# A decoder trunk on eight cores: value stores moved to GpSimd and ScalarE, more query staging tiles, output weights in pieces, sample steps of two channel blocks

## The edit

Four parts. (1) The stores of values to `v_tm` are issued by ScalarE right behind each eviction, those to `vscr` by GpSimd right behind each cast; SyncE keeps the key stores. (2) The query staging has six tiles up to the last twelve pairs and four after that; the second key load of attention is issued behind the first query loads and waits for the two new tiles' stores. (3) The output weights `o_w` are loaded in eight pieces, the first earlier in attention and one every 10 value sets. (4) The sample attention has 16 steps `j` of two channel blocks each, placed at the output blocks `SJ_AT` = 1, 2, 4, 6, 8, 9, 11, ..., 27, and none is left for the tail.

```diff
-NSU = 32
+NSJ = 16
+SJ_AT = [1 + 7 * j_ // 4 for j_ in range(NSJ)]
+def qst_use(i):
+    return (i % 6, i // 6) if i < 2 * NQ1 else (i % 4, NQ1 // 3 + (i - 2 * NQ1) // 4)
...
 def pool_kv_vb(e, vi):
...
         e.tensor_copy(out=mk(vo, ...), in_=mk(vi_, ...)).then_inc(g_vb, 1)
+        lo, nt, hb = KV_V[vi]
+        e.wait_ge(g_vb, vi + 1)
+        vs = k_vst[vi % 4][0:nt]
+        e.dma_start(out=vscr_rows(lo, nt, hb), in_=mk(vs, [vs.ap[0], (1, 768)])).then_inc(d_vscr[vi % 4], 16)
...
 def sp_kv(e):
         for r in range(16):
-            v = KV_R[r]
-            sp_kv_vout(e, v[0])
...
             sp_kv_kout(e, 2 * r)
-            sp_kv_vout(e, v[1])
             sp_kv_kout(e, 2 * r + 1)
             sp_kv_kscr(e, 2 * r)
-            sp_kv_vscr(e, v[0])
             sp_kv_kscr(e, 2 * r + 1)
-            sp_kv_vscr(e, v[1])
-            for vi in v[2:]:
-                sp_kv_vout(e, vi)
-                sp_kv_vscr(e, vi)
...
 def act_kv_vo(e, vi):
...
         e.activation(out=k_vo[vi % 4][0:nt], in_=psF[0:nt, KVB[vi], :], func=AF.Identity).then_inc(a_vo, 1)
+        e.wait_ge(a_vo, vi + 1)
+        e.dma_start(out=v_tm[lo:lo + nt, hb * 512:hb * 512 + 512], in_=k_vo[vi % 4][0:nt]).then_inc(d_vout[vi % 4], 16)
...
 def pool_q_pair(e, p):
-            if i >= 4:
-                e.wait_ge(d_qst[i % 4], 16 * (i // 4))
+            b, n = qst_use(i)
+            if n > 0:
+                e.wait_ge(qst_sem[b][0], qst_sem[b][1] + 16 * n)
...
 def pool_att(e):
-        e.wait_ge(p_vv, NSET // 2 + 30)
-        e.dma_start(out=o_w, in_=w_ob_d).then_inc(d_ccw, 16)
-        for u in range(NSU):
-            pool_smp(e, u)
+        for k in range(KC):
+            e.wait_ge(p_vv, NSET // 2 + 8 + 10 * k)
+            e.dma_start(out=o_w[:, k], in_=w_ob_d[:, k]).then_inc(d_ccw, 16)
+        for j in range(NSJ):
+            pool_smp(e, j)
...
 def act_att_first(e):
         dma_kload(e, 0)
-        dma_kload(e, 1)
...
+        for s, n in qst_sem[4:]:
+            e.wait_ge(s, n + 16 * 12)
+        dma_kload(e, 1)
...
 def pe_out(e):
             else:
-                pe_smp(e, 32)
-                pe_smp(e, 33)
-                pe_smp(e, 34)
-                pe_smp(e, 35)
-                e.wait_ge(v_co, 2 * NSU)
+                e.wait_ge(v_co, 2 * NSJ)
...
 def pe_smp(e, q):
-        if 2 <= q < NSU + 2:
-            pe_smp_s(e, q - 2)
-        if q >= 4:
-            pe_smp_v(e, q - 4)
+        if q in SJ_AT:
+            pe_smp_s(e, SJ_AT.index(q))
+        if q - 2 in SJ_AT:
+            pe_smp_v(e, SJ_AT.index(q - 2))
```

More of the change, by code:

```diff
@@ L336, in build_program @@
     d_kout = [sem("d_kout%d" % i) for i in range(4)]
-    d_kscr = [sem("d_kscr0"), sem("d_kscr1")]
+    d_kqscr = [sem("d_kqscr0"), sem("d_kqscr1")]
     d_vout = [sem("d_vout%d" % i) for i in range(4)]
@@ L533, in build_program @@
     k_st = [at("k_st%d" % i, 85696 + i * 1024 if i < 2 else 104256 + (i - 2) * 1024, [128, 512], BF16) for i in range(NKST)]
-    ks_sem = [(d_kscr[0], 0), (d_kscr[1], 0), (d_xks[0], 16), (d_xks[1], 16), (d_xks[2], 48)]
+    ks_sem = [(d_kqscr[0], 0), (d_kqscr[1], 0), (d_xks[0], 16), (d_xks[1], 16), (d_xks[2], 48)]
     cs0 = at("cs0", 129664, [128, 2, 1024], F32)
@@ L541, in build_program @@
     q_s = [at("q_s%d" % i, 70144 + i * 4096, [128, 2, 512], F32) for i in range(3)]
-    q_st = [at("q_st%d" % i, (82432, 83456, 92800, 93824)[i], [128, 512], BF16) for i in range(4)]
+    q_st = [at("q_st%d" % i, (82432, 83456, 92800, 93824, 127616, 128640)[i], [128, 512], BF16) for i in range(6)]
+    qst_sem = [(s_, 0) for s_ in d_qst] + [(d_kqscr[0], 112), (d_kqscr[1], 112)]
     q_xb = at("q_xb", 94848, [128, 384], BF16)
@@ L564, in build_program @@
     c_vn = at("c_vn", 111232, [16, KC, 128], BF16)
[L565 to L568, removed]
+    c_P = [at("c_P%d" % i, 127616 + i * 1536, [128, 384], F32) for i in range(2)]
+    c_pg = [at("c_pg%d" % i, 130688 + i * 256, [128, 2, 8, 8], BF16) for i in range(2)]
+    c_ps = at("c_ps", 131200, [128, 128], F32)
+    c_rd = at("c_rd", 69120, [128, 16], F32)
     o_w = at("o_w", 94848, [128, KC, 1024], BF16)
@@ L2240, in sp_kv_kscr @@
         e.dma_start(out=bass.AP(kscr.tensor, int(kscr.offset) + row, [[64 * T, 4], [T, 32], [1, 512]]), in_=k_st[i % NKST]).then_inc(ks_sem[i % NKST][0], 16)
[L2242 to L2251, removed]
     def k_hv(lo, n):
@@ L2434, in pool_q_pair @@
             e.wait_ge((v_qt1, v_qt2)[s], p + 1)
-            if i >= 4:
-                e.wait_ge(d_qst[i % 4], 16 * (i // 4))
-            e.tensor_tensor(out=q_st[i % 4], in0=q_s[i % 3][:, 0, :], in1=q_s[i % 3][:, 1, :], op=(ALU.subtract, ALU.add)[s]).then_inc(g_qo, 1)
+            b, n = qst_use(i)
+            if n > 0:
+                e.wait_ge(qst_sem[b][0], qst_sem[b][1] + 16 * n)
+            e.tensor_tensor(out=q_st[b], in0=q_s[i % 3][:, 0, :], in1=q_s[i % 3][:, 1, :], op=(ALU.subtract, ALU.add)[s]).then_inc(g_qo, 1)
     def qscr_rows(i):
@@ L2455, in sp_q_store @@
             e.wait_ge(g_qo, i + 1)
-            e.dma_start(out=qscr_rows(i), in_=q_st[i % 4]).then_inc(d_qst[i % 4], 16)
+            b, n = qst_use(i)
+            e.dma_start(out=qscr_rows(i), in_=q_st[b]).then_inc(qst_sem[b][0], 16)
     def pe_q(e):
@@ L2640, in pool_att @@
         e.wait_ge(d_ccw, 16 + 512)
-        e.wait_ge(p_vv, NSET // 2 + 30)
-        e.dma_start(out=o_w, in_=w_ob_d).then_inc(d_ccw, 16)
-        for u in range(NSU):
-            pool_smp(e, u)
-            if u in (24, 26):
-                pool_wup(e, 3, 0, (u - 24) // 2)
+        for k in range(KC):
[3 more added lines that the diff above has]
+            pool_smp(e, j)
+            if j in (12, 13):
+                pool_wup(e, 3, 0, j - 12)
     def pool_precast(e, i):
@@ L2652, in pool_precast, with pool_smp @@
         e.dma_start(out=dst[s, q], in_=src[s, q, :, 0:1792]).then_inc(d_ccw, 16)
[L2654 to L2660, removed]
-        e.tensor_tensor(out=tmp, in0=grp[0], in1=grp[1], op=ALU.add).then_inc(g_cg, 1)
[L2662 to L2665, removed]
+    def pool_smp(e, j):
+        P = c_P[j % 2]
+        e.wait_ge(v_cm, j + 1)
+        if j > 0:
+            e.wait_ge(g_cg, 2 * j)
+        grp = [mk(P[:, 4 * g:4 * g + 1], [P.ap[0], (12, 32), (1, 4)]) for g in range(3)]
+        tmp = split_last(c_ps, 32, 4)
+        e.tensor_tensor(out=tmp, in0=grp[0], in1=grp[1], op=ALU.add).then_inc(g_cg, 1)
+        e.wait_ge(g_cg, 2 * j + 1)
+        if j >= 2:
+            e.wait_ge(p_co, j - 1)
+        pg = c_pg[j % 2]
+        e.tensor_tensor(out=mk(pg, [pg.ap[0], (4, 32), (1, 4)]), in0=tmp, in1=grp[2], op=ALU.add).then_inc(g_cg, 1)
     def dma_kload(e, pi):
@@ L2705, in sp_smp @@
         for j in range(4, 16):
-            e.wait_ge(p_co, 2 * (j - 3))
+            e.wait_ge(p_co, j - 3)
             sp_smp_load(e, j)
@@ L2729, in sp_att @@
             if nx in (30, 46):
-                for i in range(4):
-                    e.wait_ge(d_qst[i], 16 * (18 if nx == 30 else 24))
+                for i, (s, n) in enumerate(qst_sem):
+                    e.wait_ge(s, n + 16 * (18 if nx == 46 and i < 4 else 12))
             if nx < NSTEP:
@@ L2874, in act_att_first @@
         e.wait_ge(p_qp, 1 + NQ0 + 6)
-        for i in range(4):
-            e.wait_ge(d_qst[i], 16 * 12)
+        for s, n in qst_sem:
+            e.wait_ge(s, n + 16 * 8)
         for b in range(2):
@@ L3003, in dve_att_n, with pe_smp_s @@
             e.tensor_tensor(out=oT23[num, :, c, :], in0=psF[num, b - 1:b + 1, :], in1=t_nf2[num], op=ALU.mult).then_inc(v_nm, 2)
[L3007 to L3010, removed]
+    def pe_smp_s(e, j):
+        s = j // 4
+        if j == 0:
             e.wait_ge(v_qs, 18)
[L3012 to L3037, removed]
-            e.wait_ge(d_cinvn, 16 + 32)
[L3039 to L3048, removed]
-        m.then_inc(p_co, 1)
@@ L3051, in dve_smp_o @@
[L3051 to L3058, removed]
+        e.wait_ge(d_ck[j % NCB], 32 * (j // NCB + 1))
+        if j > 0:
+            e.wait_ge(a_cp, j)
+        for i in range(2):
+            c = 2 * (j % 4) + i
+            q = qbd[:, c, s, :]
+            o = i * 192
+            for tile in range(7):
+                e.matmul(psF[:, 6, o + tile * 24:o + tile * 24 + 24], lhsT=c_kt[j % NCB][:, i, tile * 128:(tile + 1) * 128], rhs=q, start=True, stop=True)
+            m = e.matmul(psF[0:16, 6, o + 168:o + 192], lhsT=ks_all[:, c, :], rhs=q, start=True, stop=True)
@@ new lines, in pe_smp_s, with act_smp, dve_smp_m @@
+        m.then_inc(p_cs, 1)
+    def act_smp(e, j):
+        e.wait_ge(p_cs, j + 1)
+        if j >= 2:
+            e.wait_ge(g_cg, 2 * j - 2)
+        e.activation(out=c_P[j % 2], in_=psF[:, 6, 0:384], func=AF.Exp, scale=0.125).then_inc(a_cp, 1)
+    def dve_smp_m(e, j):
+        s = j // 4
+        P = split_last(c_P[j % 2], 2, 192)
+        m = masks_b[:, s * 192:(s + 1) * 192]
+        e.wait_ge(a_cp, j + 1)
+        e.tensor_tensor(out=P, in0=P, in1=mk(m, [m.ap[0], (0, 2), (1, 192)]), op=ALU.min).then_inc(v_cm, 1)
```

(46 more changed lines are left out.)

## The program it belongs to

```python
for l in range(DEPTH):                                   # DEPTH = 2
    if l == N_A_LAYERS:                                  # before the second layer: the key/value stage
        k_rows, v_rows = jnp.split(modulate(x, kv_shift, kv_scale) @ p['w_kv'], 2, axis=-1)
        k_rows = rope(k_rows.reshape(B, T, DIL_HEADS, DIL_HD), positions)
        v_rows = v_rows.reshape(B, T, DIL_HEADS, DIL_HD)
...
    y = swiglu(modulate(x, sh1, sc1), p['w_ffn1_up'][l], p['w_ffn1_down'][l])
    x = post_norm(x, FFN_RES * y, g1, p['ln_g'][l, 0], p['ln_b'][l, 0])
    h = modulate(x, sh2, sc2)
    if l < N_A_LAYERS:
        y, s_new = gla_mixer(h, ...)
    else:
        y = dilated_mixer(h, positions, k_ctx, v_ctx, ...)   # q = rope(h @ w_q), 3 groups of windows, @ w_out
    x = post_norm(x, y, g2, ...)
    y = swiglu(modulate(x, sh3, sc3), p['w_ffn2_up'][l], p['w_ffn2_down'][l])
    x = post_norm(x, FFN_RES * y, g3, ...)
# outputs: y, the GLA states, and k_rows and v_rows themselves
```

## The kernel as it stood

| | before |
|---|---|
| time, median of 3 runs | 3191.57 us |
| time of the profiled execution | 3194.57 us |
| its span on the slowest core (core 4) | 3192.0 us |
| spans of the 8 cores | 3167.4 to 3192.0 us |
| PE (TensorE matmul) busy | 2849.6 us, 89% |
| DVE (VectorE) busy | 1364.7 us, 43% |
| ACT (ScalarE) busy | 1176.0 us, 37% |
| POOL (GpSimd) busy | 484.2 us, 15% |
| DMA bytes | 363.42 MB |

### One profiled run, no edit

The page is one execution under the profiler, slowest core; times in us unless marked ns, Lnnn a source line. Parts: engine busy times, 40 slices in busy tenths (PEclk is TensorE's granted clock), DMA queues, the critical chain, the costliest instruction groups (busy, mean ns, idle before and its releaser), DMA issues.

```text
span 3192.0 us, 55481 instructions; the slowest of 8 cores (3167.4 to 3192.0 us)
## 1 busy us (share of the span) xinstructions
PE 2849.6 (89%) x19332; PEld 1604.6 (50%) x19524; DVE 1364.7 (43%) x2469; ACT 1176.0 (37%) x1921; POOL 484.2 (15%) x654
## 2 busy tenths in 40 slices
PE   3999999899969999998669999988887787999997
PEld 1445665344434446663224456644566644444664
DVE  0123424566553235236211252367676556314426
ACT  1222322655553215216422133122468755322313
POOL 0011100011121111103311001036420022000000
PEclk9999999999969999999979999999999898999998
DMA  7767876456546867747559569554458733444661
GB/s 131 136 118 119 140 124 101 53 80 75 85 86 123 147 112 129 144 65 181 163 120 136 89 97 136 85 117 105 125 133 197 184 116 82 77 74 76 129 113 54
DMA packets 213692, 363.42 MB, mean 114 GB/s; under 512 B 78816, under 2 KB 139648, under 8 KB 213168
## 3 DMA queue, kind: packets, MB, share of 16 engines
q0 software_dynamic: 82256, 236.75, 46.7%
q1 hardware_dynamic: 126816, 120.63, 12.9%
q10 hardware_dynamic: 4352, 2.49, 0.3%
HBM read 545.44 MB, written 65.78 MB: 191 GB/s over the span
## 4 chain that ended last, share of the span: by engine, by line
PE 72%; DMA 6%; issue 6%; DVE 5%; ACT 5%; SPq 5%; POOL 1%; DVEq 0%; ACTq 0%; POOLq 0%
PE psF L958 19%; PE psF L963 18%; PE psF L990 17%; PE psF L2493 3%; PE psF L1012 2%; PE psF L1585 2%; DMA f_wup<-w_up 1%; DMA qscr<-q_st 1%; SPq L2240 1%; PE psF L1513 1%; DMA x<-xin 1%; SPq L2245 1%; PE psF L1404 1%; PE psF L3089 1%; PE psF L2829 1%
## 5 line engine op out<-in xcount | busy, mean ns | idle before, releaser
L958 PE MATMUL psF<-f_h,f_wup 128*128 128x347 bf16 (+2 forms) x3481 | 692.6, 340 | 36.9 <-DMA f_wup<-w_up 10.5
L963 PE MATMUL psF<-f_h,f_wup 128*128 128x512 bf16 (+2 forms) x3494 | 689.0, 339 | 18.4 <-DVE f_g L1173 17.1
L1173 DVE TENSOR_TENSOR f_g<-psF,f_sa 128x512 bf16<-128x512 f32 (+2 forms) x440 | 258.9, 589 | 918.6 <-PE psF L963 856.2
L990 PE MATMUL psF<-f_g,f_wdn 128*128 128x512 bf16 (+2 forms) x2962 | 538.5, 343 | 10.0 <-DVE f_g L1173 7.7
L1107 ACT ACTIVATE f_sa<-psF 128x512 f32<-128x512 f32 (+2 forms) x440 | 225.5, 513 | 844.5 <-PE psF L958 821.1
L958 PEld LDWEIGHTS psF<-f_h,f_wup 128*128 128x128 bf16 x3520 | 340.1, 98 | 307.6 <-issue 51.4
L963 PEld LDWEIGHTS psF<-f_h,f_wup 128*128 128x128 bf16 x3520 | 345.5, 98 | 291.7 <-issue 24.1
L990 PEld LDWEIGHTS psF<-f_g,f_wdn 128*128 128x128 bf16 x2992 | 290.9, 98 | 251.9 <-issue 11.9
L671 DVE SCALAR_TENSOR_TENSOR x<-psF,mods,x 128x512 f32<-128x512 f32 (+2 forms) x160 | 103.0, 644 | 378.0 <-PE psF L990 344.5
L647 ACT ACTIVATE f_zq<-x 128x512 f32<-128x512 f32 (+2 forms) x140 | 76.7, 548 | 445.2 <-DVE x L671 371.8
L878 POOL DMA_DIRECT2D f_wup<-w_up x176 | 94.0, 535 | 801.8 <-PE psF L963 746.7
(11 more groups left out here) (309 smaller groups left out, 3342.2 us busy)
## 6 DMA issues: line engine op xcount, KB each, us to landing
f_wup<-w_up POOLq DMA_DIRECT2D x176, 512.0 KB, 7.8
f_wdn<-w_dn POOLq DMA_DIRECT2D x64, 704.0 KB, 7.8
ada_w<-w_ada POOLq DMA_DIRECT2D x64, 512.0 KB, 6.1
qscr<-q_st SPq DMA_DIRECT2D x96, 128.0 KB
x<-xin SPq DMA_DIRECT2D x4, 2048.0 KB
g_w<-w_in_v POOLq DMA_DIRECT2D x8, 1024.0 KB, 12.4
g_w<-w_in_r POOLq DMA_DIRECT2D x8, 1024.0 KB, 11.0
g_w<-w_outa POOLq DMA_DIRECT2D x8, 1024.0 KB, 10.9
```

The costliest lines, as they stand in the source:

```text
L958: m = e.matmul(pa, lhsT=wt[:, 0, k, :], rhs=f_h[:, k, lo - h0:lo - h0 + n], start=(k == 0), stop=(k == KC - 1))
L963: m = e.matmul(pu, lhsT=wt[:, 1, k, :], rhs=f_h[:, k, lo - h0:lo - h0 + n], start=(k == 0), stop=(k == KC - 1))
L990: m = e.matmul(Y, lhsT=f_wdn[w % 2][:, kk, :], rhs=f_g[:, kk, lo - h0:lo - h0 + n], start=(kk == 0), stop=(kk == NJ - 1))
L1173: e.tensor_tensor(out=f_g[:, j, lo - h0:lo - h0 + n], in0=bank(2 + u % 2, n), in1=f_sa[u % 2][:, 0:n], op=ALU.mult).then_inc(v_g, 1)
```

## Timing with the edit

The kernel now needs 1.4% less time.

The kernel after takes 3149.97 us, the median of 4 runs (3145.52 to 3157.86), against 3194.65 us for the kernel before (median of 4 runs, 3185.74 to 3204.51): ratio 0.9857, 95% interval 0.9833 to 0.9882, so 44.7 us less. (In some executions the cores of one die, or of both, run slower at a lower granted clock; the ratios here leave those out.) The profiled execution has its slowest core at 3156.0 us, and the other seven lie between 3126.3 and 3146.5 us.

A forecast was written before the change was run, and what follows sets the result against it. TensorE was taken to wait in the key/value stage on SyncE's one queue of stores. Sum: 3191.6 - 41 (key/value stage) - 5 (output stage) + 2 (second key load) = 3148 us, 8 times in 10 between 3122 and 3177.

The forecast's parts named there:

- one queue: Key/value stage: SyncE's issues at four lines hold 56.2%, 135 us, of the 240 us chain, so TensorE waits.
- The size of that term: Key/value stage and next FFN's start: of TensorE's waits of 36.1 + 8.4 + 17.1 = 61.6 us, two thirds, 41 us, return.
- the missing third: Key/value stage: not all 61.6 us return; vscr and k_fm transfers, 36 us of the chain, must fit a shorter time.
- the price of an issue: Key/value stage: value stores, 28.1% or 67 us of the chain in SyncE's issues, leave SyncE.
- The strongest way to slower: Key/value stage: ScalarE held 39 us by its 34 store issues, chain some 15 us longer, about 3207 us; slower overall: 0.06.
- The output product: Output stage: TensorE waits 10.8 us for sample-step exponentials; half as many, larger steps without serial tail give perhaps 5 us.
- The start of attention: Second key load of attention waits for four more stores' worth of tiles: at most a few us, counted as 2 us lost.
- The second half of attention: Output weights loaded in eight pieces move load time only: 0 us.

## Review

### Why the prediction was right, with the steps that were off

**The cause: vscr left SyncE's queue.** The prediction said that one queue, in which the stores of values stand with the stores of keys, makes TensorE wait in the key/value stage. It is so, and it is nearly all vscr, the bf16 values for the scratch: with the vscr stores alone issued by GpSimd the kernel took 0.9877 of its time (39 us less), with those to the output v_tm alone issued by ScalarE 0.9977 (7 us less); the whole change took 0.9857 (44.7 us less). Half of the gain of the vscr stores in the stage, 19 us, is in its rounds; the other half, 17 us, is at its end, where the next FFN's VectorE product waits for the last vscr store: after the whole change it starts 14 to 20 us after the last value product instead of 34 to 36. The waits for vscr were not by themselves the limit in the rounds: with eight tiles `k_vst` and every store on SyncE they were gone, and the stage was only 3.6 us shorter. What is not shown is whether issuing vscr earlier in SyncE's own order would have done as much.

**The size of that term.** I had said two thirds of TensorE's 61.6 us of waits, 41 us. The two stretches became 36.4 us shorter after (40.0 us with both stores moved and nothing else), and the waits fell from 61.6 to 24.9 us. Close, but two thirds was a choice that no row gave, so that it came so close is luck. The reason given for the missing third, that the same bytes must move in a shorter time, agrees with the trace: k_fm's median time to landing rose from 8.0 to 12.5 us, and its transfers are now 28.2% of the chain of waits.

**The step that failed: the price of an issue.** The prediction put 67 us of SyncE's time on the value stores and treated it as work that goes away. It does not. SyncE's issues took 159.5 us for 133 stores before, and 130.0 us for the 65 that are left; one issue of a store to k_fm, the keys' output, rose from 0.69 to 1.78 us in the median. With v_tm moved, whose issues held the larger share of the two in the chain of waits (16.1% against 12.0%), only 7 us came back; with v_tm's stores cut to an eighth and every issue kept, 22 us. The share of an issue line in the chain was no measure of what the line costs; it reads better as a sign of how full the queue was.

**ScalarE and GpSimd.** The strongest way to slower was that ScalarE would spend 39 us on its 34 issues. They took 12.9 us in all, at most 1.54 us (after, core 5; ns, least/median/most):

```profile
L2351 ACTq DMA_DIRECT2D v_tm<-k_vo x34: 328/338/1538, 1460.0 to 1600.1; - x34
```

GpSimd's took 23.5 us, 0.69 us each, where it had waited 79.7 us for vscr before. The Trainium skill, DMA: Bandwidth & Descriptors, "Issuing engines are not separate DMA queues", says that DMAs of all issuing engines run on the same 16 DMA engines, and that issuing from several engines only saves the time to start the DMA, usually small beside the transfer. The first half agrees with the 22 against 7 us of the shortened and the moved v_tm. The second does not hold in this stage: moving the issue of vscr took 39 us off, while SyncE's issues still filled 142.6 us of the stage (core 3) instead of 159.5 (core 4).

**The output product.** For half as many, larger sample steps and no serial tail I had said 5 us. TensorE's waits there, before (core 4, 2560 to 2760 us) and after (core 5, 2525 to 2720 us):

```profile
PE psF L3019 <- ACT c_P L3026: 10.8, 4, 4.1
...
PE psF L624 <- ACT o_z L706: 4.2, 4, 1.1
...
PE psF L621 <- ACT o_z L706: 3.5, 7, 1.0
...
PE psF L3046 <- DVE oTs L3061: 2.9, 3, 1.3
...
PE psF L623 <- ACT o_z L706: 2.3, 1, 2.3
```

```profile
PE psF L632 <- ACT o_z L715: 8.4, 6, 2.3
...
PE psF L630 <- ACT o_z L715: 6.2, 5, 3.4
...
PE psF L3022 <- ACT c_P L3030: 2.6, 2, 2.2
```

The wait for exponentials fell from 10.8 to 2.6 us, as forecast. But TensorE now waits longer for ScalarE's `o_z`: 14.6 us instead of 10.3 (with 0.3 us at L3089). The longest of these waits, 3.4 us, stands right behind the first products of the sample columns, where it was 1.0 us before. That fits a serial tail of sample steps that had hidden the end of ScalarE's work on the last tile. The four tiles are 6.8 us shorter, the rest 3.8 us longer, so 3.0 us net.

**The start of attention.** For the second key load, which now waits for more query stores, I had said 2 us lost; it is 2.3 us. The waits before (core 4, 2203 to 2420 us) and after (core 5, 2180 to 2400 us):

```profile
PE psF L2493 <- DVE q_s L2572: 8.6, 8, 2.2
...
PE psF L2812 <- POOL t_qz L2634: 5.6, 1, 5.6
PE psF L2829 <- ACT t_P L2914: 4.7, 11, 0.7
```

```profile
ACT t_P L2916 <- DMA qscr<-q_st: 69.9, 1, 69.9
...
PE psF L2829 <- ACT t_P L2916: 15.4, 13, 9.8
...
PE psF L2491 <- DVE q_s L2570: 4.9, 7, 1.9
...
PE psF L2812 <- POOL t_qz L2632: 1.5, 1, 1.5
```

ScalarE now stands in its own stream until the stores of the two new query tiles have landed, only to issue the second key load, and its first exponential comes 9.8 us late for TensorE. Shorter waits for q_s and t_qz, 7.8 us together, take much of it back.

**The second half of attention** I had given 0; it is 4.1 us shorter (4.7 us with everything but the value stores changed). TensorE's wait there for the loads of values, t_vb, is 2.7 to 7.5 us after (cores 0, 2, 5 and 6) against 10.1 to 13.8 us before (cores 0, 2, 4 and 6). The load of output weights in pieces, instead of one of 16 KB a partition, is the part of the change that touches what else is in flight then; it was not run alone, so that it is the cause stays argued. The value stores are not: with them alone moved this half was 134.2 us against 135.0 before.

The forecast of 3148 us came 2 us from the median partly because errors cancelled: 5 us too much in the key/value stage and 2 us too much in the output product, against the 4 us not seen in the second half of attention; and the slowest core, by which the time goes, gained 44.7 us where the mean over the cores gained 41.2.

### What to carry to other kernels

Where one engine issues stores for several producers in order, look for the store whose landing frees the tile that the pace hangs on, and try that one first in a queue of its own, right behind its producer. Here it was told by who waits for it (79.7 us for vscr, 14.6 us for v_tm), not by the issue line with the larger share of the chain. That wait is no forecast of the gain: more staging tiles took it away and left the stage nearly as long, as GpSimd then waited 81.3 us for the key stores of the same queue. And before an ordered stream of a busy engine gets one more wait, as ScalarE's at the start of attention, ask what stands behind it.

### What the runs showed of the hardware

- SyncE's time in issues over this stage lay between 128 and 163 us on the slowest core of eight traces: with 133 stores 159.5 us before, 162.3 with everything but the value stores changed, 158.9 with eight tiles and 140.5 with short v_tm stores; with 99 stores 159.4 with v_tm moved and 142.6 with vscr moved; with 65 stores 128.7 with both moved and 130.0 after. So an issue takes no fixed time. Stores per round times median time to landing, over the mean length of a round, is 8 x 8.2 / 10.4 = 6.3 before, 8 x 7.1 / 9.4 = 6.0 with short v_tm stores, 6 x 9.0 / 9.2 = 5.9 with vscr moved, 6 x 9.7 / 10.0 = 5.8 with v_tm moved and 4 x 12.8 / 9.1 = 5.6 with both moved. This is an estimate from the landings of k_fm and v_tm on SyncE's queue, as the traces have none for kscr and vscr there; it would fit a queue that holds about six stores, whatever their size, which no run here tested.
- Why six stores a round run in 9.2 us with vscr gone and in 10.0 us with the larger v_tm gone stays open.
- A v_tm store issued by ScalarE landed in 5.6 us in the median, in the run where it alone was moved, against 8.7 us from SyncE's queue before. The last vscr store took 14.9 to 17.4 us from issue to VectorE's start at the end of SyncE's queue, and 8.6 to 13.6 us on GpSimd's after the change.
- The granted clock of TensorE was 0.68 in the 37 us at the end of the stage before (core 4), in which it was busy for 11.46 us, and 0.89 in the 16 us that answer to them after (core 5). What the clock costs lies behind the waits: before, in the 2 us behind the wait of 17.1 us, it was 0.50 of full speed, the lower level of 1.2 GHz, and eight products took 0.58 to 0.63 us each instead of 0.38, and started 0.42 us apart instead of 0.22. In the mean over the eight cores 43.8 such slow products (over 0.48 us) stand between the first and the last value product before and 32.9 after, and 19.0 and 13.5 in the 60 us behind. At 0.21 us each that is an estimated 3.4 us of the 36.4.

```profile
1609.00:1646.00 37.00, 11.46 (x43) 4.50 (x43) 0.95 (x2) 7.15 (x10) 6.01 (x8) 0.68 0.53 133
```

```profile
1646.00:1648.00 2.00, 2.00 (x6) 0.61 (x5) 0.34 (x1) 0.44 (x1) 0.00 (x0) 0.50 0.03 8
```

```profile
1597.00:1613.00 16.00, 10.84 (x42) 4.28 (x40) 0.17 (x1) 6.48 (x9) 4.34 (x7) 0.89 0.72 181
```

(Two windows of before, one of after: from and to, length, busy us of PE, PEld, DVE, ACT and POOL with their instructions, granted clock, DMA share, GB/s.)
